# The output projection's start behind the last mLSTM head, and the order of the first loads

## The chip, the cores and the metric

The kernel runs on one core of a Trainium2 chip. The metric is the device time of one execution, in microseconds (us). The profile gives a trace of one execution: what each engine did and when, what it waited for, and the granted clock of TensorE. The engines are TensorE (PE in rows, its weight loads PEld), VectorE (DVE), ScalarE (ACT), GpSimd (POOL) and SyncE (SP), which here only issues DMAs.

## The reference

One step of a transformer-like layer for 512 prompt tokens and 8 x 4 sample tokens, 544 in all, in float32. Cut to what matters:

```python
def rmsnorm(x, g):
    y = x * lax.rsqrt(jnp.mean(x * x, axis=-1, keepdims=True) + EPS)
    return y * g
def swiglu(x, w_gu, w_down):
    g, u = jnp.split(x @ w_gu, 2, axis=-1)
    return (jax.nn.silu(g) * u) @ w_down
def mixer(h, ...):
    parts = split(h @ lw['w_in'])                  # queries, keys, values, gates, latents
    ha, (C, n, m) = mlstm_chunkwise(qa, ka, va, i_pre, logf, C0, n0, m0)   # 4 heads
    y_a = jax.nn.sigmoid(oa) * rmsnorm(ha, norm_h)
    y_b = ...                                      # attention over a paged latent cache, 8 heads
    merged = jax.nn.sigmoid(ga) * y_a + jax.nn.sigmoid(gb) * y_b
    return merged @ lw['w_out'], (ckv, kr, C, n, m)
def trunk_layer(x, ...):
    x = x + 0.5 * rmsnorm(swiglu(rmsnorm(x, g1), w_ffn1_gu, w_ffn1_down), g2)
    mix, state = mixer(rmsnorm(x, g3), ...)
    x = x + rmsnorm(mix, g4)
    x = x + 0.5 * rmsnorm(swiglu(rmsnorm(x, g5), w_ffn2_gu, w_ffn2_down), g6)
    return x, state
```

In each mLSTM head the state of every sample request is updated: `C_new = decay * C + sum over its tokens of a * v * k`.

## The kernel before

**Layout.** All activations are transposed: 128 partitions of features by 544 tokens, in two halves of 272, and 8 tiles of features. Six stages of matrix products run one after the other: gate and up of the first feed-forward ("gu1"), its down ("dn1"), the input projection ("in"), the output projection ("out"), and "gu2" and "dn2". A stage is cut into units; a unit is one column block of 128 outputs. A unit of "out" has 8 tiles of features, 3 terms and 2 halves, so 48 matmuls. The three terms come from splitting float32 into two rounded parts: x_hi w_hi + x_lo w_hi + x_hi w_lo.

**The way of a weight.** SyncE loads a unit of weights into one of two slots of `w_raw` (lines 425 to 451, and `in_unit` for "in" and the first two of "out"). ScalarE copies it to `w_hi` (`hi_part`, line 1248), VectorE subtracts to get `w_lo` (`lo_part`, line 1735) and raises `w_split`. TensorE waits for `w_split` and, where the unit reuses a PSUM bank (`acc[0]`, `acc[1]` in turn), for `acc_read`, which `take_y` (lines 1350 to 1357, square and copy of a finished unit on ScalarE) raises. SyncE may load a unit once the unit two before it has been split.

**Order.** Nothing is scheduled by a planner: each engine's program is written out by hand, and engines meet at semaphores. Each runs its own list strictly in order; SyncE's list of DMA issues too, so a DMA behind a waiting one isn't issued. `dense(n)` in the attention and head part draws n pieces of the input projection from a generator, which fills waits.

**The start.** `first_three` computes three units of "gu1" side by side, tile of x by tile of x: for each of the first tiles the step of the first unit and that of the second. `norm_in` makes x_hi and the square of each tile on ScalarE (lines 1292, 1297) and x_lo and the sum of squares on VectorE (lines 1801, 1809). The splits of the first two units (`hi_of_first`, `lo_of_first`) come ahead of `norm_in`.

**The last head.** The four mLSTM heads run in a loop over h. In a head, TensorE broadcasts row data (`head_first`, lines 1062 to 1066, read by ScalarE into `nmb` and `smp`), turns the keys (`head_keys`, lines 778 and 785), computes scores (`head_scores`) which VectorE weighs into `pt` (line 2192), then values (`head_values`, line 1091), which VectorE divides (`head_divide`, lines 2221 to 2226). `outputs(k)` is a small product of the attention branch (line 1135), which VectorE multiplies with a gate (line 2276); it shares PSUM banks with the values. In the last head (h = 3) there is no input projection left. In its place `first_outputs` (line 1151) draws the first two units of "out", computed side by side, through `ahead(n)`. `dense(1)` there turns the last values.

**The state.** `head_update(h, r)` computes for request r a product of 32 tokens by 257 columns on TensorE (line 1120) and adds it to the decayed state on VectorE (line 2233). For the last head these come at the end: r = 0 to 3, then the rest of the first two units, then r = 4 to 7, then the third unit of "out" (`dense_stage`, `unit`, line 620). SyncE, when the last update has been made, stores the state (`sC_out`, line 571), then `pC` (line 582), and then loads the fifth to eighth unit of "out" (line 432). The third and fourth are loaded before that.

**Space.** `y_mix`, the projection's output, overlaps the head's tensors, among them `vtok` (values), which the updates read. So ScalarE waits for the last update's product (`act.wait_ge(a_ready, ...)`) before `take_y` of the first unit. The projection's norm needs the function set natural_log_exp; ScalarE loads it (`preload_act_table_set`, line 1695) behind its last split of the merged input.

## Time and profile before

| | us |
|---|---|
| median of 3 runs | 1419.08 |
| lowest, highest | 1415.71, 1419.1 |
| profiled execution | 1418.16 |
| its span, first to last instruction | 1416.5 |
| TensorE busy | 1372.4 (97%) |
| VectorE busy | 673.4 (48%) |
| ScalarE busy | 462.7 (33%) |
| TensorE waits for x_lo (line 681), 16 times | 16.9 |
| of it before the first matmul | 10.1 |
| TensorE waits for the third unit of "out" (line 620) | 2.9 |

The busy time is read first: it says which engine the time goes by. Then the waits of that engine, since only they can be shortened without less work. The mean granted clock of TensorE in this execution is 0.992 of the full 2.4 GHz; the other level is 1.2 GHz.

### The profile page before, as it was taken

How to read it: one execution, taken by the hardware profiler on the slowest of the kernel's cores; microseconds unless marked ns; L12 is line 12 of the kernel's file. 1: busy time of each engine (PE TensorE's matmuls, PEld its weight loads, DVE VectorE, ACT ScalarE, POOL GpSimd, SP SyncE). 2: the span in 40 equal slices, each digit the busy share in tenths (PEclk: the TensorE clock that was granted, in tenths of full speed). 3: DMA queues.
4: the chain of work that ended last, by engine and by line, in shares of the span. 5: the costliest groups of instructions: out<-in, count | busy, mean ns of one | idle time of the engine just before them, and what ended most of it. 6: DMA issues, size and time to landing. Idle time of an engine off the chain costs nothing.

```text
span 1416.5 us, 30544 instructions
## 1 busy us (share of the span) xinstructions
PE 1372.4 (97%) x12105; PEld 1288.9 (91%) x12105; DVE 673.4 (48%) x1226; ACT 462.7 (33%) x811; POOL 144.6 (10%) x275
## 2 busy tenths in 40 slices
PE   7999999999999999999999999989899999999996
PEld 7999999999989978887789888779799999999995
DVE  5444444422267544554553556563844444442225
ACT  5222222322245243434442332233632222232221
POOL 0000000000002105555550000000000000000000
PEclk9999999999999999999999999999999999999998
DMA  4222222232235637777676134315132222233221
GB/s 153 90 89 89 89 88 86 95 103 82 97 125 202 203 94 218 234 212 217 204 221 227 40 111 151 107 46 196 54 96 81 86 87 87 89 106 102 83 82 64
DMA packets 80608, 173.05 MB, mean 122 GB/s; under 512 B 12089, under 2 KB 46906, under 8 KB 79098
## 3 DMA queue, kind: packets, MB, share of 16 engines
q1 hardware_dynamic: 72314, 154.87, 33.4%
q0 software_dynamic: 8192, 16.79, 4.1%
q8 instruction: 67, 1.10, 0.3%
q14 instruction: 35, 0.29, 0.1%
HBM read 157.55 MB, written 14.07 MB: 121 GB/s over the span
## 4 chain that ended last, share of the span: by engine, by line
PE 92%; DVE 5%; issue 1%; ACT 1%; DMA 0%; SPq 0%; DVEq 0%; ACTq 0%
PE acc L620 53%; PE acc L821 17%; PE acc L651 2%; PE acc L681 2%; PE bank_a L892 1%; PE bank_a L923 1%; PE acc L941 1%; PE acc L963 1%; PE acc L995 1%; PE bank_a L778 1%; PE acc L1091 1%; PE acc L967 1%; PE acc L778 1%; PE bank_a L927 1%; DVE tmp L1794 1%
## 5 line engine op out<-in xcount | busy, mean ns | idle before, releaser
L1735 DVE TENSOR_TENSOR w_lo<-w_raw,w_hi 128x1024 fp32r<-128x1024 f32 (+1 forms) x160 | 208.8, 1305 | 201.3 <-ACT w_hi L1248 197.6
L620 PE MATMUL acc<-x_hi,w_hi 128*128 128x272 f32 x1376 | 285.0, 288 | 2.9 <-DVE w_lo L1735 2.9
L620 PE MATMUL acc<-x_hi,w_lo 128*128 128x272 f32 x1376 | 284.0, 288 | 0.0
L620 PE MATMUL acc<-x_lo,w_hi 128*128 128x272 f32 x1376 | 283.6, 288 | 0.0
L1248 ACT ACTIVATE w_hi<-w_raw 128x1024 fp32r<-128x1024 f32 (+1 forms) x160 | 178.4, 1115 | 141.6 <-PE acc L620 76.0
L620 PEld LDWEIGHTS acc<-x_hi,w_hi 128*128 128x128 f32 x1376 | 215.3, 189 | 3.3 <-DVE w_lo L1735 3.3
L620 PEld LDWEIGHTS acc<-x_lo,w_hi 128*128 128x128 f32 x1376 | 216.1, 189 | 0.0
L620 PEld LDWEIGHTS acc<-x_hi,w_lo 128*128 128x128 f32 x1376 | 215.3, 189 | 0.0
L821 PE MATMUL acc<-x_hi,w_hi 128*128 128x272 f32 x656 | 199.5, 304 | 0.0
L821 PE MATMUL acc<-x_hi,w_lo 128*128 128x272 f32 x656 | 191.9, 292 | 0.0
L821 PE MATMUL acc<-x_lo,w_hi 128*128 128x272 f32 x656 | 191.7, 292 | 0.0
L417 POOL DMA_DIRECT2D pg<-in_lat x256 | 137.8, 538 | 199.9 <-issue 133.6
L1844 DVE TENSOR_TENSOR gt<-acc,rpre 128x544 f32<-128x544 f32 x82 | 59.4, 724 | 153.5 <-PE acc L620 153.5
L821 PEld LDWEIGHTS acc<-x_hi,w_hi 128*128 128x128 f32 x656 | 123.6, 188 | 9.4 <-issue 7.9
L821 PEld LDWEIGHTS acc<-x_lo,w_hi 128*128 128x128 f32 x656 | 123.7, 189 | 5.2 <-issue 4.7
L620 PE MATMUL acc<-h_hi,w_hi 128*128 128x272 f32 x616 | 127.0, 287 | 0.0
L821 PEld LDWEIGHTS acc<-x_hi,w_lo 128*128 128x128 f32 x656 | 123.5, 188 | 3.6 <-issue 3.6
L620 PE MATMUL acc<-h_hi,w_lo 128*128 128x272 f32 x616 | 126.7, 288 | 0.0
L620 PE MATMUL acc<-h_lo,w_hi 128*128 128x272 f32 x616 | 126.5, 287 | 0.0
L1347 ACT ACTIVATE h_hi<-sg 128x544 f32 (+1 forms) x44 | 29.0, 658 | 217.2 <-DVE sg L1850 217.1
L620 PEld LDWEIGHTS acc<-h_lo,w_hi 128*128 128x128 f32 x616 | 96.3, 188 | 0.0
L620 PEld LDWEIGHTS acc<-h_hi,w_lo 128*128 128x128 f32 x616 | 95.9, 189 | 0.0
(313 smaller groups left out, 1733.8 us busy)
## 6 DMA issues: line engine op xcount, KB each, us to landing
w_raw<-in_w_gu SPq DMA_DIRECT2D x88, 512.0 KB, 3.4
pg<-in_key_t SPq DMA_DIRECT2D x256, 96.0 KB, 2.6
w_raw<-in_w_dn SPq DMA_DIRECT2D x32, 704.0 KB, 4.0
w_raw<-in_w_in SPq DMA_DIRECT2D x44, 512.0 KB, 4.4
pg<-in_lat POOLq DMA_DIRECT2D x256, 64.0 KB, 2.8
g_mid<-sq SPq DMA_DIRECT2D x16, 272.0 KB, 3.5
st<-in_c SPq DMA_DIRECT2D x4, 1028.0 KB, 5.3
out_sC<-st SPq DMA_DIRECT2D x4, 1028.0 KB, 3.9
```

Source lines behind the costliest of these rows:

```text
L417: eng.dma_start(pg[c % 2][:, q, j, PAGE + ROPE:PGW], one(lat, page_of(eng, c, q, j)))\
L620: ins = nc.tensor.matmul(acc[pair][:, a, 0:HT], w[:, slot, n * P:(n + 1) * P], v[:, k, a * HT:(a + 1) * HT], start=first and n == 0 and te ...
L651: ins = nc.tensor.matmul(acc[pair][:, a, 0:HT], w[:, m, n * P:(n + 1) * P], v[:, k, HALF[a]], start=first and n == 0 and term == 0, stop=l ...
L681: ins = nc.tensor.matmul(acc[pair_of[j]][:, a, 0:HT], w, v[:, k, HALF[a]], start=k == 0 and term == 0, stop=k == KD - 1 and term == 2)
L778: ins = nc.tensor.transpose(b[0:c, at_col:at_col + r], src, ident[0:r, 0:r])
L821: ins = nc.tensor.matmul(acc[0][:, a, 0:HT], w[:, i % 2, k * P:(k + 1) * P], v[:, k, a * HT:(a + 1) * HT], start=k == 0 and term == 0, sto ...
L892: ins = nc.tensor.matmul(b[:], wp[:, k * 384 + m * P:k * 384 + (m + 1) * P], cq[:, k, 0:SEQ], start=k == 0, stop=k == 1)
L923: nc.tensor.matmul(b[:, 0:n], ql[:, h % 2, c * P:n], ckvT[:, 0:n], start=True, stop=False)
L1248: nc.scalar.activation(whi[:, slot, 0:tiles * P], raw[:, slot, 0:tiles * P], ACT.Copy)\
L1347: nc.scalar.activation(col(hhi, i * 2 + j // 2), sg[:, 1, :], ACT.Copy)\
L1735: nc.vector.tensor_tensor(wlo[:, slot, 0:tiles * P], raw[:, slot, 0:tiles * P], f32(whi[:, slot, 0:tiles * P]), ALU.subtract).then_inc(w_s ...
L1844: nc.vector.tensor_tensor(halves(gt[:, j % 2, :]), src, r, ALU.mult).then_inc(acc_read, 1)
```

## The change

It has four parts.

1. Start: the first load of x is issued ahead of the second weight unit's. The second unit's split moves behind the second tile of x, on ScalarE and on VectorE.
2. Begin of the last head: TensorE does `head_first` ahead of the turn of the last values; ScalarE and VectorE split the second unit of "out" at the head's begin and no longer in its middle.
3. End of the last head: the updates r = 4 to 7 come behind the third unit on TensorE and behind the fourth unit's split on VectorE. ScalarE no longer waits for them before `take_y`; `y_mix` begins where `pt` does, so it doesn't overlap `vtok`.
4. The table load comes behind the copy of the third unit.

SyncE's list is changed only at the start.

```diff
--- before.py
+++ after.py
@@ -235,6 +235,7 @@
         cursor[0] = Z_AT
         qk = put("qk", [P, 2, 2, T])
         vtok = put("vtok", [P, 2, NT + 1, 257])
+        PT_AT = cursor[0]
         pt = put("pt", [P, NT, SEQ])
         hn = put("hn", [P, NT + 1, DV])
         st = put("st", [P, NB * 257])
@@ -257,7 +258,7 @@
         ssr = put("ssr", [P, 4, 8])
         den = put("den", [P, 4])
         eb, hsq = [accq, tmp], rt
-        y_mix = at("y_mix", [P, KD, T], Z_AT + size([P, KD, T]))
+        y_mix = at("y_mix", [P, KD, T], PT_AT)
 
         def next_queries(h, late):
 
@@ -438,9 +439,10 @@
                 elif name == "gu1":
                     weight_units(name, 0, 1)
                     sp.dma_start(vecs[:], vecs_d).then_inc(vecs_landed, 16)
-                    sp.dma_start(raw[:, 1, 0:KD * P], w_gu1[1]).then_inc(w_landed[1], 16)
                     for j in range(4):
                         sp.dma_start(x[:, 2 * j:2 * j + 2, :], xT[:, 2 * j:2 * j + 2, :]).then_inc(x_landed[j], 16)
+                        if j == 0:
+                            sp.dma_start(raw[:, 1, 0:KD * P], w_gu1[1]).then_inc(w_landed[1], 16)
                         if j == 1:
                             weight_units(name, 2, 1)
                     sp.wait_ge(w_split, 2)
@@ -745,6 +747,9 @@
                             pe.wait_ge(raw_read, 1 if name == "gu1" else 3)
                         unit(4 * i + (u0 + j), j % 2, 0 if start and norm else 4 * i + (g0 + j), j % 2, xhi, xlo,
                              range(KD), True, True)
+                        if start and name == "out" and j == 2:
+                            for r in range(4, NB):
+                                head_update(HA - 1, r)
                 if n // 4 > 2:
                     trips(pe, n // 4, body)
                 else:
@@ -1168,10 +1173,10 @@
             pe.wait_ge(v_read, V.taken(f"o{HB - 1}"))
             for h in range(HA):
                 last = h == HA - 1
+                fill = 0 if last else 12
+                head_first(h)
                 if last:
                     dense(1)
-                fill = 0 if last else 12
-                head_first(h)
                 dense(fill)
                 head_keys(h)
                 dense(fill)
@@ -1223,8 +1228,6 @@
             for r in range(4):
                 head_update(HA - 1, r)
             ahead(2 * UNIT_MM)
-            for r in range(4, NB):
-                head_update(HA - 1, r)
             dense_stage("out", None)
             dense_stage("gu2", "f2pre")
             down("dn2", KF)
@@ -1295,6 +1298,8 @@
                     if n >= 2:
                         act.wait_ge(sq_added, n - 1)
                     nc.scalar.activation(sq[:, n % 2, cols], x[:, k, cols], ACT.Square).then_inc(sq_written, 1)
+                    if norm == "f1pre" and s == 1:
+                        hi_of_first(name, 1)
                     if s == 2 and second_half:
                         second_half()
                         inverse_half(POST[norm], rpost, D, 1)
@@ -1390,7 +1395,6 @@
             nc.scalar.preload_act_table_set(LOG_EXP)
             act.wait_ge(setup, 1)
             hi_of_first("gu1", 0)
-            hi_of_first("gu1", 1)
             act.wait_ge(vecs_landed, 16)
             norm_in("f1pre", V_F1PRE)
             gate_up("gu1", "f1pre", 0)
@@ -1660,10 +1664,13 @@
             act.wait_ge(rtok_scaled, 1)
             for h in range(HA):
                 last = h == HA - 1
+                fill = 0 if last else 12
+                if last:
+                    act.wait_ge(w_used, STAGE["out"][0])
+                    next_unit("out", 0, 0, KD)
+                head_first(h)
                 if last:
                     dense(1)
-                fill = 0 if last else 12
-                head_first(h)
                 dense(fill)
                 head_keys(h)
                 dense(fill)
@@ -1674,8 +1681,6 @@
                     head_decay(h, j)
                 dense(2 * fill)
                 if last:
-                    act.wait_ge(w_used, STAGE["out"][0])
-                    next_unit("out", 0, 0, KD)
                     for k in range(4):
                         split_merged(k)
                 dense(fill)
@@ -1692,12 +1697,11 @@
                 split_merged(k)
 
             u0, n, _, g0, _ = STAGE["out"]
-            nc.scalar.preload_act_table_set(LOG_EXP)
             for m in range(KD):
                 if m != 1:
                     next_unit("out", m // 4, m % 4 if m else 1, n)
                 if m == 0:
-                    act.wait_ge(a_ready, A.filled(f"u{HA - 1}{NB - 1}"))
+                    nc.scalar.preload_act_table_set(LOG_EXP)
                 if m < KD - 2:
                     n_ = SQ_ADDED["mpost"] + m
                     take_y(y_mix, m, m, u0 + m, n_, n_ % 2)
@@ -1809,6 +1813,8 @@
                             ins = nc.vector.tensor_tensor(accq[:, cols], accq[:, cols], sq[:, n % 2, cols], ALU.add)
                         ins.then_inc(sq_added, 1)
                     if fresh is None:
+                        if s == 2:
+                            lo_of_first(name, 1)
                         if s == 5:
                             lo_of_first(name, 2)
                     elif s == 2:
@@ -1884,7 +1890,6 @@
             nc.vector.tensor_scalar(vhalf[:, 0:8], vecs[:, V_F1POST:V_F1POST + 8], 0.5, None, ALU.mult)
             link(nc.vector.tensor_scalar(vhalf[:, 8:16], vecs[:, V_F2POST:V_F2POST + 8], 0.5, None, ALU.mult))
             lo_of_first("gu1", 0)
-            lo_of_first("gu1", 1)
             norm_in("f1pre", V_F1PRE)
             gate_up("gu1", "f1pre", 0)
             down("dn1", "f1post")
@@ -2293,6 +2298,7 @@
                 last = h == HA - 1
                 if last:
                     dense(1)
+                    next_unit("out", 0, 0)
                 fill = 0 if last else 12
                 head_first(h)
                 dense(2 * fill)
@@ -2304,7 +2310,6 @@
                 head_own(h)
                 dense(2 * fill)
                 if last:
-                    next_unit("out", 0, 0)
                     outputs(4)
                     split_merged(0)
                     split_merged(1)
@@ -2345,11 +2350,14 @@
             for k in (6, 7):
                 merge(k)
                 split_merged(k)
-            for r_ in range(NB):
+            for r_ in range(4):
                 head_update(HA - 1, r_)
             for m in range(KD):
                 if m != 1:
                     next_unit("out", m // 4, m % 4 if m else 1)
+                if m == 2:
+                    for r_ in range(4, NB):
+                        head_update(HA - 1, r_)
                 if m < KD - 2:
                     n_ = SQ_ADDED["mpost"] + m
                     sum_square(Y_SQUARES["mpost"] + m, n_, n_ % 2, m == 0)
```

The order of TensorE around the third unit, before. acc0 and acc1 in L1151 are the first two units, L1120 the updates r = 4 to 7, L620 on acc0 the third unit and on acc1 the fourth:

```order
L1151 MATMUL acc1<-x_lo_67,w_hi_50 128x272 x2
L1151 MATMUL acc1<-x_hi_66,w_lo_51 128x272 x2
L1120 MATMUL acc2<-vtok_117,akb_124 128x257 x2
L1120 MATMUL bank_a0<-vtok_117,akb_124 128x257
L1120 MATMUL bank_a1<-vtok_117,akb_124 128x257
L620 MATMUL acc0<-x_hi_66,w_hi_50 128x272 x2
...
L620 MATMUL acc0<-x_hi_66,w_lo_51 128x272 x2
L620 MATMUL acc1<-x_hi_66,w_hi_50 128x272 x2
```

And now (L1156, L1125 and L622 are the same instructions):

```order
L1156 MATMUL acc1<-x_lo_67,w_hi_50 128x272 x2
L1156 MATMUL acc1<-x_hi_66,w_lo_51 128x272 x2
L622 MATMUL acc0<-x_hi_66,w_hi_50 128x272 x2
...
L622 MATMUL acc0<-x_hi_66,w_lo_51 128x272 x2
L1125 MATMUL acc2<-vtok_117,akb_124 128x257 x2
L1125 MATMUL bank_a0<-vtok_117,akb_124 128x257
L1125 MATMUL bank_a1<-vtok_117,akb_124 128x257
L622 MATMUL acc1<-x_hi_66,w_hi_50 128x272 x2
```

The updates stand behind the third unit's 48 matmuls instead of ahead of them.

VectorE at the same place, before. L2289 is the last split of the merged input, L2233 the state updates, L1735 the splits of the third and later units, L1862 and L1865 the sums of squares of finished units:

```order
L2289 TENSOR_TENSOR x_lo_67<-olat_80,x_hi_66 128x544
L2233 SCALAR_TENSOR_TENSOR st_120<-st_120,smp_134,acc2 128x257 x2
L2233 SCALAR_TENSOR_TENSOR st_120<-st_120,smp_134,bank_a0 128x257
L2233 SCALAR_TENSOR_TENSOR st_120<-st_120,smp_134,bank_a1 128x257
L2233 SCALAR_TENSOR_TENSOR st_120<-st_120,smp_134,acc2 128x257 x2
L2233 SCALAR_TENSOR_TENSOR st_120<-st_120,smp_134,bank_a0 128x257
L2233 SCALAR_TENSOR_TENSOR st_120<-st_120,smp_134,bank_a1 128x257
L1735 TENSOR_TENSOR w_lo_51<-w_raw_49,w_hi_50 128x1024
L1862 COPY accq_57<-sq_56 128x544
L1865 TENSOR_TENSOR accq_57<-accq_57,sq_56 128x544
L1735 TENSOR_TENSOR w_lo_51<-w_raw_49,w_hi_50 128x1024
L1865 TENSOR_TENSOR accq_57<-accq_57,sq_56 128x544
```

And now:

```order
L2294 TENSOR_TENSOR x_lo_67<-olat_80,x_hi_66 128x544
L2238 SCALAR_TENSOR_TENSOR st_120<-st_120,smp_134,acc2 128x257 x2
L2238 SCALAR_TENSOR_TENSOR st_120<-st_120,smp_134,bank_a0 128x257
L2238 SCALAR_TENSOR_TENSOR st_120<-st_120,smp_134,bank_a1 128x257
L1739 TENSOR_TENSOR w_lo_51<-w_raw_49,w_hi_50 128x1024
L1868 COPY accq_57<-sq_56 128x544
L1871 TENSOR_TENSOR accq_57<-accq_57,sq_56 128x544
L1739 TENSOR_TENSOR w_lo_51<-w_raw_49,w_hi_50 128x1024
L2238 SCALAR_TENSOR_TENSOR st_120<-st_120,smp_134,acc2 128x257 x2
L2238 SCALAR_TENSOR_TENSOR st_120<-st_120,smp_134,bank_a0 128x257
L2238 SCALAR_TENSOR_TENSOR st_120<-st_120,smp_134,bank_a1 128x257
L1871 TENSOR_TENSOR accq_57<-accq_57,sq_56 128x544
```

The split of the third unit follows the first four updates; the other four follow the split of the fourth.

ScalarE there, before. L1657 is the copy of the merged input, L1248 the copy of a weight unit, L1356 and L1357 are `take_y`:

```order
L1657 ACTIVATE x_hi_66<-olat_80 128x544 x4
L1695 ACT_TABLE_LOAD
L1248 ACTIVATE w_hi_50<-w_raw_49 128x1024
L1356 ACTIVATE sq_56<-acc0 128x544
L1357 ACTIVATE y_mix_137<-acc0 128x544
L1356 ACTIVATE sq_56<-acc1 128x544
L1357 ACTIVATE y_mix_137<-acc1 128x544
L1248 ACTIVATE w_hi_50<-w_raw_49 128x1024
```

And now:

```order
L1661 ACTIVATE x_hi_66<-olat_80 128x544 x4
L1251 ACTIVATE w_hi_50<-w_raw_49 128x1024
L1704 ACT_TABLE_LOAD
L1361 ACTIVATE sq_56<-acc0 128x544
L1362 ACTIVATE y_mix_137<-acc0 128x544
L1361 ACTIVATE sq_56<-acc1 128x544
L1362 ACTIVATE y_mix_137<-acc1 128x544
L1251 ACTIVATE w_hi_50<-w_raw_49 128x1024
```

The table load changed places with the third unit's copy, and stands right ahead of the first `take_y`.

## Rows read from the trace of the kernel before

**Rows 1.** The page, busy us and share of the span for each engine:
```profile
PE 1372.4 (97%) x12105; PEld 1288.9 (91%) x12105; DVE 673.4 (48%) x1226; ACT 462.7 (33%) x811; POOL 144.6 (10%) x275
```

**Rows 2.** Chain (start, us, what), then timeline ([idle before <-what ended it]), first 16 us:
```profile
2.26 6.08 DMA x<-in_xT
...
6.58 1.06 ACT L1265 ACTIVATE w_hi<-w_raw 128x1024 fp32r<-128x1024 f32 x1 [1.09 <-DMA w_raw<-in_w_gu]
...
8.42 0.75 ACT L1292 ACTIVATE x_hi<-x,vecs 128x544 fp32r<-128x544 f32 x1 [0.79 <-DMA x<-in_xT]
...
9.07 0.64 ACT L1297 ACTIVATE sq<-x 128x544 f32<-128x544 f32 x1
...
7.67 1.29 DVE L1744 TENSOR_TENSOR w_lo<-w_raw,w_hi 128x512 fp32r<-128x512 f32 x2 [0.85 <-ACT w_hi L1265]
...
10.13 0.79 PE L681 MATMUL acc<-x_hi,w_hi 128*128 128x272 f32 x2 [10.13 <-DVE x_lo L1801]
...
14.80 0.61 PE L681 MATMUL acc<-x_lo,w_hi 128*128 128x272 f32 x2
...
15.26 0.41 PE L681 MATMUL acc<-x_hi,w_lo 128*128 128x272 f32 x2
```

**Rows 3.** Timeline of TensorE, last head (start us, us, engine, line, operation, count):
```profile
915.42 0.65 PE L778 MATMUL bank_a<-consts,qk 128*128 128x128 f32 x4 [0.32 <-ACT nmb L1606]
...
923.83 1.54 PE L1091 MATMUL acc<-vtok,pt 128*128 128x257 f32 x6 [1.26 <-DVE olat L2276]
```

**Rows 4.** Timeline of ScalarE and VectorE, last head:
```profile
914.77 0.60 ACT L1606 ACTIVATE nmb<-bank_a 128x512 f32<-128x512 f32 x1 [0.26 <-PE bank_a L1062]
...
922.11 1.23 DVE L1735 TENSOR_TENSOR w_lo<-w_raw,w_hi 128x1024 fp32r<-128x1024 f32 x1 [0.36 <-ACT w_hi L1248]
...
925.22 0.15 DVE L2221 COPY den<-acc 128x1 f32<-128x1 f32 x1
```

**Rows 5.** Windows: PE, PEld, DVE, ACT, POOL busy, PE clock, DMA share, GB/s:
```profile
912.50:913.50 1.00, 0.83 (x12) 0.58 (x12) 0.12 (x1) 0.00 (x0) 0.00 (x0) 1.00 0.33 131
```

**Rows 6.** Timeline of TensorE, end of the first two units and the third's begin:
```profile
954.78 0.49 PE L1120 MATMUL acc<-vtok,akb 32*128 32x257 f32 x2
...
958.36 0.82 PE L620 MATMUL acc<-x_hi,w_hi 128*128 128x272 f32 x2 [2.86 <-DVE w_lo L1735]
```

**Rows 7.** Timeline of ScalarE around both of its table loads:
```profile
949.92 1.28 ACT L1695 ACT_TABLE_LOAD   x1
...
953.45 1.06 ACT L1248 ACTIVATE w_hi<-w_raw 128x1024 fp32r<-128x1024 f32 x1 [2.24 <-PE acc L1151]
...
955.64 0.62 ACT L1356 ACTIVATE sq<-acc 128x544 f32<-128x544 f32 x1 [1.13 <-PE bank_a L1120]
...
1024.91 1.28 ACT L1337 ACT_TABLE_LOAD   x1
...
1026.20 0.66 ACT L1343 ACTIVATE sg<-gt 128x544 f32<-128x544 f32 x1
```

**Rows 8.** Chain of waits around the third unit, and a full-speed stretch of it:
```profile
955.53 1.64 DVE st L2233 x4
...
958.36 26.78 PE acc L620 x192
...
31.56 359.90 PE acc L620 x2892
```

**Rows 9.** Timeline of SyncE's DMA issues after the last head:
```profile
957.19 0.34 SPq L571 DMA_DIRECT2D out_sC<-st  x1
...
958.33 18.58 SPq L432 DMA_DIRECT2D w_raw<-in_w_out  x4
```

**Rows 10.** Windows, columns as in rows 5, behind the state's store:
```profile
958.00:963.50 5.50, 5.14 (x22) 5.14 (x23) 2.52 (x4) 0.75 (x1) 0.00 (x0) 0.50 1.08 335
...
963.50:966.50 3.00, 3.00 (x23) 3.00 (x23) 0.00 (x0) 0.00 (x0) 0.00 (x0) 0.89 0.73 266
```

## The prediction

> **What bounds the kernel now.** I read the page first: TensorE is busy for 1372.4 of 1416.5 us, so 44 us is all that it waits [rows 1]. Its waits come next. The longest of all are the 10.1 us before the first matmul [rows 2]; the longest for the split of a weight is one of 2.86 us [rows 6]. The other engines matter only where TensorE waits for them, so I read the places of the change one by one in the timeline. I call the eight units of the output projection first to eighth; the first two are computed inside the last head, the third is where the 2.9 us stand.
>
> **Part 1, the start.** Before, the first load of x is in place at 2.26 + 6.08 = 8.34 us, the load of the second weight unit, issued ahead of it, at 6.58, and TensorE starts at 10.13 [rows 2]. With the two loads exchanged x is in place at about 6.6. ScalarE needs 0.75 + 0.64 us for a tile of x, less 0.1 of overlap, 1.3 [rows 2]. So x_hi is there at 7.35, x_lo some 0.8 us later, and TensorE does the first unit's first step from 8.4 on, 1.7 us earlier. But its next instructions belong to the second unit, and that unit's split now comes behind two tiles of x on both engines: ScalarE reaches it at 6.6 + 2 x 1.3 = 9.2 and copies for 1.06 us, VectorE subtracts for 1.29 us [rows 2], done at 11.6. Before, the second unit's first step came right behind the first's: six matmuls, three pairs 0.46 us apart at the half clock of that stretch (14.80 to 15.26), so at 10.13 + 1.37 = 11.50. From here on all is as before, 0.1 us late. TensorE also sat at 1.2 GHz until 15.26, 5.1 us after its start [rows 2]. If the rise comes at the same moment it costs nothing; if it comes 5.1 us after the unbroken run at 11.6, 1.5 us more are run at half speed, 0.7 us. I take the middle. Sum: +0.4, between -0.2 and +0.9.
>
> **Part 2, the begin of the last head.** The matmuls of head_first go ahead of the turn of the last values, and so fill TensorE's wait before that turn. ScalarE, though, now has the second unit's copy ahead of nmb. It can't begin before its weight is in SBUF. That load is queued behind the next state and the gates; in the stretch 912.50 to 913.50 the queue still moves 131 GB/s [rows 5], so it is in place at about 913.6 (913.1 to 914.1). Copy 1.06 us, nmb 0.6 [rows 4]: TensorE can turn the keys at 915.3, where it was at 915.42 [rows 3]. VectorE, with the subtraction of 1.23 us ahead of nmd, is some 0.5 us late there, but ScalarE's ak and exponentials are not. So this half gives 0 (-0.3 to +0.8). The gain is further down: the same 1.23 us stood on VectorE at 922.11, right ahead of outputs(4), and TensorE waited 1.26 us for that product before 923.83 [rows 3, 4]. Now outputs(4) follows TensorE's own four matmuls; VectorE reaches its first division at 924.2, where it was at 925.22 [rows 4]. From there VectorE and TensorE alternate through the whole head, so the 1.0 us holds to its end (0.5 to 2.2). Everything up to the first unit's last matmul moves by -1.0.
>
> **Part 3, the third unit.** Before: TensorE ends the first two units at 954.78, does eight small matmuls, and waits until 958.36 [rows 6]. The chain is: second half of the updates on VectorE 1.64 us, then the split of the third unit, 1.2 us [rows 4, 8]. Both leave the path, and so does ScalarE's wait for the updates. What is late next? ScalarE copies the third unit at 953.45 (it waits for the first unit's matmuls) [rows 7], VectorE has it split 2.3 us later, at 955.75. But the third unit writes the bank of the first, which take_y(0) must have read, and now the table load stands ahead of take_y. Before it ran at 949.92 in 1.28 us of idle time, for nothing [rows 7]. Now: 953.45 + 0.96 + 1.28 = 955.7, square and copy 0.62 us each: 956.93. With part 2: 955.93, that is 2.4 us earlier than 958.36.
> The row behind the other table load shows no more than its length: the next activation starts at 1026.20, 1.28 us after that load's start at 1024.91, and the table load's own row says 1.28 [rows 7]. The Trainium skill, page "ScalarE: Activation LUTs", section "What ACT_TABLE_LOAD costs", puts about 1.38 us of drain on top. By it the third unit would begin 1.4 us later; the row speaks against it.
>
> **The clock in the third unit.** It ran at 1.2 GHz from its start to about 964: the mean is 0.50 over 958.00 to 963.50 and 0.89 in the stretch behind [rows 10]. Unit three to six take 26.78 us for 192 matmuls, where 2892 at full speed take 359.90, or 5.97 us a unit [rows 8]: 2.9 us more, of which I count 2.4 to 2.5 as clock. Before the fall there were 0.7 us of small matmuls and 2.9 us of nothing. Now 2.2 us of nothing lie between dense matmuls. I take it as kept: the unit ends at 955.93 + 5.97 = 961.9. If it is lost, at 964.3.
>
> **What comes instead.** The second half of the updates stands behind the third unit on TensorE (0.7 us, 961.9 to 962.6), and VectorE, waiting for it, does the four additions. SyncE stores the state only behind the last of them, and its queue is in order: state (1028 KB), pC (514 KB), then the load of the fifth unit. Before, the store went out at 957.19, pC behind it, and that load at 958.33, over 14 us ahead of the fifth unit's begin [rows 9]. Now the store goes 2.4 us after the updates begin (954.78 to 957.19), so at 964.35. How long does the load behind it take? Before, the queue moved 335 GB/s over 5.5 us and 266 over 3.0 [rows 10], 2.64 MB: the state, pC and two weight units, 2566 KB. The first of the two weights is complete when 2054 KB (2.10 MB) have gone, at about 964.5, and I allow 0.5 to 1.2 us more until the waiting engine sees it, an estimate. That is 7.8 to 8.5 us after the store's issue. Copy, subtraction and the steps between them add 2.4. So the fifth unit can begin 0.05 + 2.41 + 8.15 + 2.4 = 13.0 us after the third ends (12.4 to 13.9): at 974.9. TensorE has by then done 0.7 + 6.0 us of work and waits 6.3 us, from 968.6. Before, the fifth unit began two units ahead of the end of that run: 958.36 + 26.78 - 2 x 6.1 = 972.9. So it begins 2.0 us later than before, and the 2.4 us of part 3 are given back with more.
> After so long a wait the clock falls, as it did at 957 after less. Coming back cost 2.4 us there (5.6 us at half speed would be 2.8, the first stretch 2.4); I take 2.4 (1.5 to 3.0). The later loads are issued by TensorE's pace and stay ahead.
> The Trainium skill, page "DMA: Bandwidth & Descriptors", section "Queues, rings and completion order", says that copies of one issuer need not complete in order. If that let the weight past the stores, the second rival below would be right; the windows show the four transfers as one block and can't exclude it.
>
> **Sum.** +0.4 (start) + 2.0 (fifth unit, with all gains ahead of it in it) + 2.4 (clock after the wait) = +4.8 us. On the profiled execution, 1418.16, that is 1423.0; on the median of the runs, 1419.08, it is 1423.9. I say 1423.4. A measurement of this kernel can tell 0.3%, 4.3 us, from no change.
>
> **Rivals.**
> - Clock lost in the third unit too: it ends 2.4 us later, and store, load and fifth unit with it. +7.2, 1425.8. For it: 2.2 us of idle are not much less than the 2.9, with small matmuls ahead, that sufficed before [rows 6]; against: the 1.26 us at 923 did nothing to the clock, and these follow dense work [rows 3]. 28%.
> - Not slower: the load of the fifth unit passes the stores and is in place as fast as such a load is alone, 4.1 us after an issue 0.8 us behind the store. Then the fifth unit can begin 0.05 + 2.41 + 4.9 + 2.4 = 9.8 us after 961.9, at 971.7, 1.2 us earlier than before; with the clock term halved, since the wait is 3 us, +0.4 - 1.2 + 1.2 = +0.4, 1419.0. It decides as soon as the load is in place less than 5 us after the store's issue. 12%.
> - The drain behind the table load: 1.4 us more, 1424.8. 5%.
> - The change brings its gains without the wait, because the state's store does not hold the queue: 2.4 + 2.5 less 0.7 and 0.4, -3.8 or a little more, 1414.9. The order of SyncE speaks against it. 5%.
> - The forecast: 50%.
>
> **Range and chances.** The forecast reaches from 1419.5 (early load, last head 2.2 earlier, clock back soon) to 1426, the first rival to 1428.5. 1417.5 to 1428 takes in the second rival and leaves out under 2 in 10. Slower by over 0.3% (above 1423.3): 0.62 of the forecast, nearly all of the first and third: 0.62. Within: 0.33. Faster: the fourth, 0.05.
>
> **What would show it.** Start: first matmul near 8.4 us, then a gap to 11.6. Last head: no 1.26 us before the first values; TensorE's wait before the third unit near 2.2 us, ended by y_mix, not w_lo. Decisive: the store of the state some 2.4 us behind the third unit, the fifth unit's load right behind it, and a wait of 5 to 7 us at L622 with the clock at 0.50 after it. If that wait is under 3 us, I am wrong.

## The result, and the profile after

| | before | after |
|---|---|---|
| median of 5 runs each, us | 1418.48 | 1424.20 |
| lowest, highest | 1415.71, 1419.1 | 1422.33, 1424.64 |
| profiled execution | 1418.16 | 1422.33 |
| its span | 1416.5 | 1420.6 |

The ratio is 1.0041, with a 95% interval of 1.0031 to 1.0052: the changed kernel is 5.8 us slower (4.4 to 7.4). The two profiled executions differ by 4.2 us, so they show a little less than the medians do.

The first line of the page of the kernel after is to be compared with [rows 1]. TensorE's own work is the same, 1371.0 against 1372.4 us busy, and the time has gone into waiting. Under it are the longest waits of TensorE (what waited, for what, us in all, times, longest):

```profile
PE 1371.0 (97%) x12105; PEld 1287.5 (91%) x12105; DVE 673.6 (47%) x1226; ACT 462.6 (33%) x811; POOL 144.1 (10%) x275
```

```profile
PE acc L683 <- DVE x_lo L1805: 15.5, 16, 8.7
PE acc L622 <- DVE w_lo L1739: 6.2, 1, 6.2
PE acc L622 <- ACT y_mix L1362: 2.3, 1, 2.3
PE bank_a L640 <- DVE accq L1782: 2.1, 2, 1.7
PE acc L683 <- DVE w_lo L1748: 1.4, 1, 1.4
```

Before, the third unit had one wait of 2.9 us for its split weight. Now it has one of 2.3 us for `y_mix`, and a new one of 6.2 us for the split weight of the fifth unit stands behind it.

Where the new wait comes from is read in the chain of work that ended last of the kernel after (start, us, what):

```profile
952.22 1.28 ACT L1704
...
954.80 7.77 PE acc L622 x48
...
963.63 1.27 DVE st L2238 x3
...
965.84 7.31 DMA w_raw<-in_w_out
...
973.18 1.06 ACT w_hi L1251
974.26 1.24 DVE w_lo L1739
975.55 13.74 PE acc L622 x96
```

Behind the third unit's 48 matmuls and the held-back updates the chain leaves TensorE for 13 us: the additions on VectorE, the issue of the stores, the load of the fifth unit, its copy and its subtraction. These are the rows of TensorE, VectorE, SyncE and ScalarE there, kernel after, to be compared with [rows 6, 7, 9]:

```profile
962.50 0.49 PE L1125 MATMUL acc<-vtok,akb 32*128 32x257 f32 x2
...
963.23 0.88 DVE L2238 SCALAR_TENSOR_TENSOR st<-st,smp,acc 128x257 f32<-128x257 f32 x2 [5.35 <-PE acc L1125]
...
964.92 0.34 SPq L573 DMA_DIRECT2D out_sC<-st  x1
965.30 0.43 SPq L584 DMA_DIRECT2D out_pC<-pC  x1
965.84 11.97 SPq L433 DMA_DIRECT2D w_raw<-in_w_out  x4
...
973.18 1.06 ACT L1251 ACTIVATE w_hi<-w_raw 128x1024 fp32r<-128x1024 f32 x1 [9.43 <-DMA w_raw<-in_w_out]
...
975.55 0.82 PE L622 MATMUL acc<-x_hi,w_hi 128*128 128x272 f32 x2 [6.16 <-DVE w_lo L1739]
```

The store of the state waited for the additions. The load of the fifth unit stood behind it in SyncE's list and was issued at 965.84, where it was issued at 958.33 before [rows 9]. It needs nothing of the additions: it only needs the third unit's slot of `w_raw`, which was split by 953.4 here and by 958.3 in the kernel before. ScalarE had waited 9.43 us for it.

Against the kernel before, at marks that both have:

| mark | before | after | difference |
|---|---|---|---|
| first matmul | 10.13 | 8.69 | -1.44 |
| sum of squares of x on TensorE | 28.97 | 29.70 | +0.73 |
| first values of the last head | 923.83 | 923.04 | -0.79 |
| end of the first two units | 954.78 | 952.54 | -2.24 |
| begin of the third unit | 958.36 | 954.80 | -3.56 |
| begin of the fifth unit | 973.20 | 975.55 | +2.35 |
| end of the sixth unit | 985.14 | 989.29 | +4.15 |

(952.54 is the third unit's begin less its wait of 2.26. Before, the fifth unit's begin is 958.36 + 26.78 less two units of 5.97 [rows 8].) At the end of the sixth unit the difference is that of the whole spans, 4.1 us. So what lies behind this place adds nothing to it.

### The profile page after: what moved, and what is told of

It is laid out like the page before. It is cut to its first block, busy times and chain, and to the rows that moved or that the text cites. A ratio compares the mean times of both kernels' runs of the same rounds, so it can differ in the third digit from the quotient of the medians.

```text
span 1420.6 us, 30544 instructions
## 1 busy us (share of the span) xinstructions
PE 1371.0 (97%) x12105; PEld 1287.5 (91%) x12105; DVE 673.6 (47%) x1226; ACT 462.6 (33%) x811; POOL 144.1 (10%) x275
## 4 chain that ended last, share of the span: by engine, by line
PE 90%; DVE 6%; DMA 1%; issue 1%; ACT 1%; SPq 0%; DVEq 0%; ACTq 0%
PE acc L622 52%; PE acc L826 17%; PE acc L653 2%; PE acc L683 2%; PE bank_a L897 1%; PE bank_a L928 1%; PE acc L946 1%; PE acc L968 1%; PE acc L1000 1%; PE acc L1096 1%; DMA w_raw<-in_w_out 1%; PE bank_a L783 1%; PE acc L972 1%; PE bank_a L932 1%; PE acc L783 1%
## 5 line engine op out<-in xcount | busy, mean ns | idle before, releaser
L622 PE MATMUL acc<-x_hi,w_hi 128*128 128x272 f32 x1376 | 285.4, 289 | 8.4 <-DVE w_lo L1739 6.2
L622 PE MATMUL acc<-x_hi,w_lo 128*128 128x272 f32 x1376 | 283.9, 289 | 0.0
L622 PE MATMUL acc<-x_lo,w_hi 128*128 128x272 f32 x1376 | 283.8, 288 | 0.0
L622 PEld LDWEIGHTS acc<-x_hi,w_hi 128*128 128x128 f32 x1376 | 215.3, 189 | 9.2 <-DVE w_lo L1739 6.4
L622 PEld LDWEIGHTS acc<-x_lo,w_hi 128*128 128x128 f32 x1376 | 216.4, 189 | 0.0
L622 PEld LDWEIGHTS acc<-x_hi,w_lo 128*128 128x128 f32 x1376 | 215.4, 189 | 0.0
L622 PE MATMUL acc<-h_hi,w_hi 128*128 128x272 f32 x616 | 127.1, 287 | 0.0
L622 PE MATMUL acc<-h_hi,w_lo 128*128 128x272 f32 x616 | 126.6, 288 | 0.0
L622 PE MATMUL acc<-h_lo,w_hi 128*128 128x272 f32 x616 | 126.5, 287 | 0.0
L622 PEld LDWEIGHTS acc<-h_lo,w_hi 128*128 128x128 f32 x616 | 96.3, 188 | 0.0
L622 PEld LDWEIGHTS acc<-h_hi,w_lo 128*128 128x128 f32 x616 | 95.9, 188 | 0.0
```

The lines of the kernel that those rows point to most:

```text
L622: ins = nc.tensor.matmul(acc[pair][:, a, 0:HT], w[:, slot, n * P:(n + 1) * P], v[:, k, a * HT:(a + 1) * HT], start=first and n == 0 and te ...
```

## The experiments

Eleven kernels were run. Times in this section are medians and ratios to the kernel before, with 95% intervals; 0.3% is 4.3 us. The kernel before was run anew beside each group of them, and its median lay between 1416.3 and 1418.5 us. So kernels of different groups are compared by their ratios and not by their medians. The groups are `e1` to `e4`, `e5` to `e8`, `e9` and `e10`, and `e11`.

**The updates alone** (`e2_updates_alone`): the kernel before with part 3 only.

```diff
             ahead(2 * UNIT_MM)
-            for r in range(4, NB):
-                head_update(HA - 1, r)
             dense_stage("out", None)
...
+                        if start and name == "out" and j == 2:
+                            for r in range(4, NB):
+                                head_update(HA - 1, r)
```

> The kernel before with only the second half of the updates moved behind the third unit (and y_mix in its new place, without ScalarE's wait for them); start, last head's begin and table load as before. Queue theory: the third unit begins near 955.7 instead of 958.4, the wait before the fifth unit is there with 6 to 6.5 us; 1422 to 1424.5, slower than before by 0.2 to 0.4%. Start-and-head rival: faster than before, by the 2.7 us of the earlier third unit less 0.7, 1416.5.

Measured: 1422.98 us, ratio 1.0041 (1.0028 to 1.0055), the same as the whole change. Its timeline:

```profile
954.09 0.52 PE L621 MATMUL acc<-x_hi,w_hi 128*128 128x272 f32 x2 [0.98 <-DVE w_lo L1735]
...
962.69 0.34 SPq L572 DMA_DIRECT2D out_sC<-st  x1
...
963.62 11.83 SPq L433 DMA_DIRECT2D w_raw<-in_w_out  x4
...
970.81 1.06 ACT L1250 ACTIVATE w_hi<-w_raw 128x1024 fp32r<-128x1024 f32 x1 [9.29 <-DMA w_raw<-in_w_out]
...
973.17 0.82 PE L621 MATMUL acc<-x_hi,w_hi 128*128 128x272 f32 x2 [6.02 <-DVE w_lo L1735]
```

So part 3 alone makes a loss as large as that of the whole change. The third unit waits only 0.98 us here, for its split and not for `y_mix`, since the table load stands in its old place; the wait of 6 us before the fifth unit is there all the same.

**All but the updates** (`e3_no_updates`): the kernel after with the updates back behind the first two units, the reverse of the diff above.

> The changed kernel with the updates where they were (start, last head's begin and table load as changed). Queue theory: no wait before the fifth unit; the start costs 0.7 us, the head gives back about 1.5, the table load nothing since take_y waits for the updates anyway: 1417 to 1418.5, no difference from the kernel before. Start-and-head rival: 1424, as the changed kernel.

Measured: 1417.85 us, ratio 1.0004 (0.9993 to 1.0015). The third unit again waits 2.9 us for its split (begin 957.65) and no wait stands at the fifth. Parts 1, 2 and 4 together are worth nothing that a measurement of this kernel can tell. Part 4 can't cost anything here, since the third unit waits for its split and not for `y_mix`, as before.

**The loads first** (`e1_loads_first`): the kernel after, with the fifth and sixth unit's loads ahead of the store's wait.

```diff
                 if h == HA - 1:
                     weight_units("out", 2, 2)
+                    weight_units("out", 4, 2)
                 sp.wait_ge(a_read, A.taken(f"u{h}{NB - 1}"))
                 sp.dma_start(sC_out[h], st[:]).then_inc(st_out, 16)
...
             sp.dma_start(pC_out, pC[:]).then_inc(small_out, 16)
-            weight_stage("out", 4)
+            weight_units("out", 6, 2)
```

> The changed kernel, with SyncE's loads of the fifth and sixth unit of the projection issued ahead of its wait for the last state update (so ahead of the stores of the state and of pC); the seventh and eighth stay behind them. Queue theory (the store's wait holds the load): the wait of 6.2 us before the fifth unit goes, and with it the half clock behind it (3.5 us at half speed, 1.7 us); about 8 us less than the changed kernel, 1416, some 2 us under the kernel before. Rival, start and head (the loss comes from the exchanged loads at the start and from the copy at the last head's begin that waits for its weight): nothing changes, 1424. Rival, traffic (the 1.5 MB of stores slow the load whatever its place): the wait shrinks by the issue alone, 1 us, 1423.

Measured: 1415.04 us, ratio 0.9993 (0.9984 to 1.0003). By the two ratios that is 0.48% or 6.8 us (about 5 to 9) below the changed kernel; 8 were expected. Only the order of SyncE's list is different. Its longest waits of TensorE, among which the 6.2 us are no longer found, and its DMA issues:

```profile
PE acc L684 <- DVE x_lo L1806: 14.6, 14, 8.4
PE acc L623 <- ACT y_mix L1363: 2.3, 1, 2.3
PE bank_a L641 <- DVE accq L1783: 2.1, 2, 1.7
```

```profile
953.67 4.75 SPq L433 DMA_DIRECT2D w_raw<-in_w_out  x2
...
965.10 0.34 SPq L574 DMA_DIRECT2D out_sC<-st  x1
965.49 0.43 SPq L585 DMA_DIRECT2D out_pC<-pC  x1
966.87 6.45 SPq L433 DMA_DIRECT2D w_raw<-in_w_out  x2
```

The store goes out as late as in the changed kernel (965.10 and 964.92), and it costs nothing. It was not the late store that cost the time, but the load that stood behind it. This is the direct test of the forecast's main step.

**One store less ahead of the load** (`e4_pC_later`): the kernel after with `pC` stored behind the last four loads.

```diff
-            sp.dma_start(pC_out, pC[:]).then_inc(small_out, 16)
             weight_stage("out", 4)
+            sp.dma_start(pC_out, pC[:]).then_inc(small_out, 16)
```

> The changed kernel with the store of pC (514 KB) moved behind the loads of the fifth to eighth unit. A dose of the suspected cause: the load of the fifth unit then stands behind 1028 KB and not 1542 KB. Queue theory with the stores' own time in it: pC's transfer (2.3 us at the 224 GB/s of that stretch) and 0.4 us of issue leave the way, the wait falls from 6.2 to 3.6 us, 1421.5. If only the issue counts (the DMA engines work on all at once): 0.4 us, 1423.8. Start-and-head rival: 1424.

Measured: 1422.8 us, ratio 1.0040 (1.0026 to 1.0054), against 1.0041 of the changed kernel. But the wait did get shorter, in its timeline:

```profile
968.06 0.34 SPq L573 DMA_DIRECT2D out_sC<-st  x1
968.51 10.39 SPq L433 DMA_DIRECT2D w_raw<-in_w_out  x4
...
974.26 1.06 ACT L1251 ACTIVATE w_hi<-w_raw 128x1024 fp32r<-128x1024 f32 x1 [7.38 <-DMA w_raw<-in_w_out]
...
976.63 0.82 PE L622 MATMUL acc<-x_hi,w_hi 128*128 128x272 f32 x2 [4.10 <-DVE w_lo L1739]
```

With 514 KB less ahead of it the copy begins 6.20 us behind the state's store instead of 8.26, and the wait is 4.10 instead of 6.16 us, where 3.6 were expected. Of these 2.06 us, 0.47 are the earlier issue (0.45 us behind the store's issue and no longer 0.92); the other 1.59 are the load's own time, 5.75 us from its issue to the copy instead of 7.34. So `pC` ahead of the load was paid for. Whether the load stands behind it or shares the DMA engines with it isn't told apart. An estimate by the 4.1 us median of this load in the kernel before: some 3 of the 6.16 us are spent beside or behind the two stores, and the other 3 come from the late issue alone.

The 2.1 us don't show in the ratio, though its interval, some 2 us to either side, doesn't exclude them. The trace shows where half of them go. Here too the clock is down for 6.8 us, but a shorter wait holds less of that stretch: fifth and sixth unit take 14.8 us (976.63 to 991.40), and 13.7 in the changed kernel, so 1.0 us of the 2.1 is lost again. The profiled execution is the slowest of five and lost the full clock at three more places (the table further down).

**The table load back** (`e6_loads_table`): `e1_loads_first` with the table load ahead of the third unit's copy, as before.

```diff
+            nc.scalar.preload_act_table_set(LOG_EXP)
             for m in range(KD):
...
-                if m == 0:
-                    nc.scalar.preload_act_table_set(LOG_EXP)
```

> As e1 (fifth and sixth unit's loads ahead of the stores), and ScalarE's table load back in its old place behind the last split of the merged input. If the table load stands in the third unit's way, TensorE's wait of 2.3 us before that unit falls to 1.0 us and is ended by the split w_lo, not by y_mix; and it should keep the full clock there, which gives 1.3 us, or up to 3 with the clock, on e1: 1412 to 1414. Rival (the split is as late): no change.

Measured: 1412.22 us, ratio 0.9962 (0.9949 to 0.9975). By the ratios that is 0.31% or 4.4 us (about 2 to 7) below `e1_loads_first`. The third unit's begin in its timeline:

```profile
954.08 0.52 PE L623 MATMUL acc<-x_hi,w_hi 128*128 128x272 f32 x2 [0.97 <-DVE w_lo L1739]
```

The wait falls from 2.26 to 0.97 us, the length of the table load, and TensorE keeps its full clock over the third unit, where both the changed kernel and `e1_loads_first` ran 3.4 us of it at 1.2 GHz. 1.3 us of wait and 1.7 of clock are 3.0, within what the ratios give. Part 4, costed in the prediction as what is late next, was itself a loss once the updates were moved: a table load that had been free was put into the path.

**The start alone** (`e5_start_alone`): the kernel before with part 1.

```diff
-                    sp.dma_start(raw[:, 1, 0:KD * P], w_gu1[1]).then_inc(w_landed[1], 16)
                     for j in range(4):
                         sp.dma_start(x[:, 2 * j:2 * j + 2, :], xT[:, 2 * j:2 * j + 2, :]).then_inc(x_landed[j], 16)
+                        if j == 0:
+                            sp.dma_start(raw[:, 1, 0:KD * P], w_gu1[1]).then_inc(w_landed[1], 16)
```

> The kernel before with only the start changed (first load of x ahead of the second weight unit's, second unit's split behind the second tile of x). By the first comparison: TensorE starts near 8.7 us instead of 10.1, waits 1.4 us for the second unit's split, does its first step at 11.8 instead of 11.5, and reaches the sum of squares (the matmuls on bank_a near 29 us) 0.3 us later, or up to 2.2 us later where the rise of the clock falls late. Rival (an early start pays): it comes 1.4 us earlier there. The whole time is within 0.3% either way.

Measured: 1415.85 us, ratio 0.9992 (0.9981 to 1.0002), so between 2.7 us faster and 0.3 us slower. Its timeline shows the gap that was forecast, with the first matmul at 7.86 and the second unit's first at 10.96:

```profile
10.96 0.82 PE L682 MATMUL acc<-x_hi,w_hi 128*128 128x272 f32 x2 [1.40 <-DVE w_lo L1746]
```

The traces of all kernels speak against part 1. From the first matmul to the sum of squares took 18.8 us before, 17.9 in `e2_updates_alone`, 18.7 in `e10_head_alone` and 18.6 in `e11_all_old_start`, all with the old start; with the new one it took 21.0, 21.4, 21.6, 20.6, 21.2 and 21.6. What is won at the first matmul is lost again ahead of the sum, and more. That sum stood at 28.2 to 29.0 (four profiles, mean 28.6) with the old start and at 29.0 to 31.2 (six, mean 29.9) with the new. The first matmul itself moved between 7.7 and 9.7 us among the six kernels with the new start, so single profiles don't settle a term of 0.4 us, and the ratio only bounds it.

**TensorE's steps exchanged** (`e7_pe_start`): `e6_loads_table`, and TensorE does the first unit's second step ahead of the second unit's first, which fills the gap.

```diff
                 step(0, 0)
+                if name == "gu1":
+                    ready(1)
+                    step(0, 1)
...
                 step(1, 0)
-                ready(1)
-                step(0, 1)
+                if name != "gu1":
+                    ready(1)
+                    step(0, 1)
                 step(1, 1)
```

> As e6, and at the start TensorE does the first unit's second step ahead of the second unit's first. The x tile for it is ready near 9.8 us. Expected: the gap of 1.4 us before the second unit's split goes, the sum of squares near 28 us comes 1.4 us earlier than in e6, 0.7 us earlier than in the kernel before; in the time about 1 us less than e6. Rival (VectorE's pace of 1.33 us a tile of x sets the end of that stretch): no gain at the sum of squares.

Measured: 1411.52 us, ratio 0.9953 (0.9938 to 0.9969). The step of 0.09% from `e6_loads_table` is within the measurement's width. In the trace the gap of 1.40 us is gone and the sum of squares stands at 27.36 instead of 29.33.

**The head's begin alone** (`e10_head_alone`): the kernel before with part 2.

```diff
+                if last:
+                    act.wait_ge(w_used, STAGE["out"][0])
+                    next_unit("out", 0, 0, KD)
+                head_first(h)
                 if last:
                     dense(1)
```

> The kernel before with the second unit's copy and split moved to the last head's begin, and nothing else. By the forecast ScalarE's copy waits for its weight until about 914, the keys' turn on TensorE starts at 915.4 to 915.9, and the heads' values come some 1.0 us earlier than 923.83. By the rival, that the copy at the begin only moves the wait from the divide to the keys, they come at 923.5 or later. Either way the time is within 0.3% of the kernel before.

Measured: 1417.04 us, ratio 0.9998 (0.9987 to 1.0008). In its timeline:

```profile
913.45 1.06 ACT L1248 ACTIVATE w_hi<-w_raw 128x1024 fp32r<-128x1024 f32 x1 [3.92 <-DMA w_raw<-in_w_out]
...
915.05 0.66 PE L778 MATMUL bank_a<-consts,qk 128*128 128x128 f32 x4 [0.77 <-ACT nmb L1606]
...
922.49 1.54 PE L1091 MATMUL acc<-vtok,pt 128*128 128x257 f32 x6 [0.24 <-DVE olat L2277]
```

The head's first values come 1.34 us earlier than in [rows 3], 1.11 of it since the end of the input projection (911.62 here, 911.85 before). The 1.26 us for `olat` have become 0.24, while the wait before the keys' turn has grown from 0.32 to 0.77 us. The forecast of -1.0 stands, and the rival (no gain) is out.

**The copy behind the head's rows** (`e8_all`): `e7_pe_start`, and ScalarE and VectorE do `head_first` ahead of the second unit's copy and subtraction.

```diff
+                head_first(h)
                 if last:
                     act.wait_ge(w_used, STAGE["out"][0])
                     next_unit("out", 0, 0, KD)
-                head_first(h)
...
                 if last:
                     dense(1)
-                    next_unit("out", 0, 0)
                 fill = 0 if last else 12
                 head_first(h)
+                if last:
+                    next_unit("out", 0, 0)
```

> As e7, and in the last head ScalarE and VectorE split the second unit behind nmb and smp (head_first) instead of ahead of them, so that the load that lands near 914 holds neither. Expected: TensorE's wait of 1.2 to 1.4 us before the turn of the keys goes, and the one before the third score with it; the last head ends about 1 us earlier than in e7; with all parts 1410 to 1413, faster than before by 0.3 to 0.5%. Rival (ScalarE's copy only moves its microsecond to the exponentials): no gain on e7.

Measured: 1409.81 us, ratio 0.9944 (0.9930 to 0.9957). This is the fastest kernel of the study, 7.9 us (6.1 to 9.9) below the kernel before. The step of 0.09% from `e7_pe_start` alone is within the measurement's width. The two places of the study in its timeline:

```profile
919.45 1.54 PE L1101 MATMUL acc<-vtok,pt 128*128 128x257 f32 x6 [0.24 <-DVE olat L2285]
...
949.94 0.52 PE L623 MATMUL acc<-x_hi,w_hi 128*128 128x272 f32 x2 [0.97 <-DVE w_lo L1743]
```

TensorE turns the keys at 912.57 without a wait; one of 1.25 us for `pt`, 0.94 in the changed kernel, stays further on, against the expectation. The first values come 9.46 us behind the end of the input projection (909.99), where the changed kernel took 10.44. The span of this profile is 1406.3 us, and from 908 to 984 us the clock stays at its upper level.

**The fastest without the moved updates** (`e9_all_no_updates`): `e8_all` with the updates where the kernel before has them. The table load stands there in `e8_all` already, so the updates are the only difference.

> The best version so far (e8_all) with the twelve held-back state updates and the table load put back to their places of the kernel before. If moving the updates is worth its price once the queue of loads is free, the third unit waits some 2.9 us again for its split weight where the best version waits 0.97, and the time is 1.5 to 2.5 us above that version's 1409.8, at about 1412. The rival, that the updates hide nothing there that the weight's split doesn't set anyway, gives the same time as the best version within 0.7 us.

Measured: 1413.29 us, ratio 0.9969 (0.9959 to 0.9979), 0.25% or 3.5 us (about 1 to 6) above `e8_all`, where 1.5 to 2.5 were expected. The third unit begins after the old wait:

```profile
953.88 0.82 PE L622 MATMUL acc<-x_hi,w_hi 128*128 128x272 f32 x2 [2.87 <-DVE w_lo L1743]
```

From the end of the first two units to the third's begin it is 3.58 us (950.30 to 953.88), in `e8_all` 0.97; that is 2.6 us, and its third unit runs 3.4 us at half the clock besides, which costs up to 1.7. So moving the updates is right in itself, and worth some 3.5 us once the loads don't stand behind the store.

**The fastest with the old start** (`e11_all_old_start`): `e8_all` with the start of the kernel before, in SyncE, ScalarE, VectorE and TensorE.

> The best version so far (e8_all) with the start of the kernel before: first load of x behind the second weight unit's, the second unit's split at the begin, TensorE's steps in the old order. If the early x with TensorE's exchanged steps is worth what the traces of the start suggest, the first sum of squares comes 1.0 to 1.6 us later than the best version's 27.2 and the time is 1 to 2 us above its 1409.8, near 1411.3. The rival, that the moment at which the first loads land varies by more than the start's order is worth, gives a time within 0.7 us of 1409.8.

Measured: 1410.96 us, ratio 0.9956 (0.9942 to 0.9970). The intervals of this kernel and of `e8_all` overlap; the ratios differ by 0.12%, 1.7 us, with some 2.7 us to either side. The sum of squares stands at 28.15 instead of 27.23. Early x with the exchanged steps is worth about 1 us by the trace; the times can't tell it from nothing.

## Why the forecast held, and which steps of it didn't

**The order of SyncE.** This step decides, and it held in each of its terms. The forecast had the store's issue 2.41 us behind the updates' begin; it was 2.42 (962.50 to 964.92). It had the load ready 8.15 us after the store's issue; ScalarE's copy began after 8.26 (964.92 to 973.18). It had the fifth unit 13.0 us behind the third's end; it was 13.05. It had a wait of 6.3 us; it was 6.16. `e2_updates_alone` shows that part 3 alone makes the loss, and `e1_loads_first` that the order of SyncE's list is the cause and not the late store itself.

**The stores ahead of the load.** Behind the store's issue the DMA engines have no pause; 1.95 MB are moved by 972. Windows of the kernel after, columns as in [rows 5]:

```profile
965.00:968.00 3.00, 3.00 (x27) 3.00 (x26) 0.53 (x1) 0.00 (x0) 0.00 (x0) 1.00 0.77 315
968.00:972.00 4.00, 1.39 (x12) 1.17 (x10) 0.00 (x0) 0.00 (x0) 0.00 (x0) 1.00 0.98 251
```

The second rival had a load that passes the stores. It landed 7.3 us after its issue and over 8 behind the store's, where that rival wanted less than 5, and taking the 514 KB of `pC` from ahead of it made it usable 2.06 us sooner. The Trainium skill, page "DMA: Bandwidth & Descriptors", section "Queues, rings and completion order", allows copies of one issuer to complete out of order. That may be so, but no run here shows a gain from it.

**The clock in the third unit.** Here the forecast took one of two cases and got a part of the other. It said that 2.2 us of idle between dense matmuls would keep the clock. Windows of the kernel after show that it fell, for half as long as before [rows 10]; the first rival had the fall, with its full price of 2.4 us:

```profile
955.00:958.50 3.50, 3.50 (x17) 3.50 (x17) 1.95 (x2) 1.62 (x3) 0.00 (x0) 0.51 0.02 5
...
972.50:979.00 6.50, 3.45 (x15) 3.46 (x16) 3.09 (x3) 3.03 (x4) 0.00 (x0) 0.51 0.48 168
```

The third unit took 7.70 us to its end (954.80 to 962.50), not 5.97. The 1.7 us didn't show in the sum, since nearly as much went the other way. The kernel before ran at half speed from 947 to 950 and this execution of the changed one didn't, so that from the first values to the end of the first two units it took 29.50 us instead of 30.95. That is 1.45 us. The forecast knew nothing of it; it is luck that the two nearly cancel. The third unit was to end at 962.3 (961.9 and the start's 0.4) and ended at 962.50.

**The clock after the wait.** The second row above is the fall after the 6.16 us. The forecast was 2.4 us for coming back, between 1.5 and 3.0. Fifth and sixth unit took 13.74 us where two units at full speed take 11.94: 1.8 us. The term was read from the third unit of the kernel before, which came back later (5.6 us after its begin; here at 979, 3.5 us after).

**What the third unit waits for.** Right in kind and size: 2.26 us, ended by `y_mix`, and not by the split. The rows of ScalarE, kernel after, as forecast from [rows 7]:

```profile
952.22 1.28 ACT L1704 ACT_TABLE_LOAD   x1
953.52 0.62 ACT L1361 ACTIVATE sq<-acc 128x544 f32<-128x544 f32 x1
954.04 0.62 ACT L1362 ACTIVATE y_mix<-acc 128x544 f32<-128x544 f32 x1
```

The square begins 1.30 us after the table load does. The drain of 1.38 us that the third rival took from the Trainium skill ("ScalarE: Activation LUTs", "What ACT_TABLE_LOAD costs") isn't there. What the forecast missed is that the swap was a loss by itself: it subtracted 1.28 us from the gain without asking what its absence would give, and `e6_loads_table` shows 3.0 us by the trace, 4.4 by the ratios.

**The last head.** Forecast -1.0; `e10_head_alone` measures -1.11, and the changed kernel -1.54 (from 911.85 to 923.83 before, from 912.60 to 923.04 after). The clock fell in this stretch in the kernel before and not in the changed one. Against `e2_updates_alone` and `e5_start_alone`, which have the old head without a fall and take 11.52 us, the gain of the changed kernel is 1.08. The load that ScalarE's copy waits for was forecast in place by 914.1 at the latest and came at 914.8; two rows of the kernel after:

```profile
914.87 1.06 ACT L1251 ACTIVATE w_hi<-w_raw 128x1024 fp32r<-128x1024 f32 x1 [4.36 <-DMA w_raw<-in_w_out]
...
916.47 0.66 PE L783 MATMUL bank_a<-consts,qk 128*128 128x128 f32 x4 [1.22 <-ACT nmb L1610]
```

So the wait before the keys' turn grew from 0.32 [rows 3] to 1.22 us. The turn, forecast 0, was 1.05 us late, of which 0.75 is the later end of the input projection (3.57 us behind that end before, 3.87 after); the 0.3 left are inside the bounds given. VectorE's first division started at 924.47; 924.2 was forecast.

**The start.** Forecast +0.4, between -0.2 and +0.9; this trace has +0.73 at the sum of squares. The first matmul at 8.69 (8.4 forecast) and the gap before 11.79 (11.6) are as described. The forecast read the half clock of this stretch from the pace of the matmuls, pairs 0.46 us apart and then 0.25; the granted clock of the profile's windows reads 1.00 there in both kernels, so the pace is all that shows it. It rose at 16.0 to 16.4, where it rose at 15.3 before: between the forecast's two cases, 15.3 and 16.7. By the runs of `e5_start_alone` the term is -1.1 us (-2.7 to +0.3); by the traces it is rather above 0. The size stays open.

**The sum.** +4.8 forecast on the profiled execution, +4.2 measured there. It is made of a fifth unit 2.35 us late, where 0.4 for the start and 2.0 were forecast, and 1.8 us of clock instead of 2.4. The 2.0 rest on 6.1 us a unit for the kernel before; with the 5.97 of [rows 8] they are 1.7. The medians differ by 5.7 us, 0.9 more than the sum.

## What to carry to other kernels

When work is moved back in time, look at every in-order list that waits for it, and at what stands behind that wait and does not need it: here a store's wait held back a load that the kernel before had issued nearly 15 us ahead of its use, and a third unit begun 3.56 us earlier was followed by a new wait of 6.16 us and 1.8 us of lost clock. The cure moves one line, so that what is needed first is issued ahead of the wait. A free instruction (a table load in idle time) that a change puts on the path should be costed both ways, since leaving it where it was may be worth more than the change.

## What the runs showed of the hardware

**The granted clock fell at different places from kernel to kernel, with the same work there.** The stretches at 1.2 GHz between 908 and 984 us, their lengths summed from the mean clock in windows of 1 us of each profile, and the idle times of TensorE before the third unit:

| kernel | wait before the third unit | stretches at half clock (begin near, us long) |
|---|---|---|
| before | 2.86 | 916, 3.4; 947, 3.4; 957, 6.8 |
| after | 2.26 | 955, 3.4; 972, 6.8 |
| `e1_loads_first` | 2.26 | 956, 3.4 |
| `e2_updates_alone` | 0.98 | 970, 6.8 |
| `e3_no_updates` | 2.87 | 957, 3.4 |
| `e4_pC_later` | 2.26 | 918, 3.4; 948, 3.4; 959, 3.4; 976, 6.8 |
| `e5_start_alone` | 2.87 | none |
| `e6_loads_table` | 0.97 | 945, 3.4 |
| `e7_pe_start` | 0.97 | 915, 3.4; 945, 3.4 |
| `e8_all` | 0.97 | none |
| `e9_all_no_updates` | 2.87 | 943, 3.4; 954, 3.4 |
| `e10_head_alone` | 2.87 | 916, 3.4; 946, 3.4; 957, 3.4 |
| `e11_all_old_start` | 0.97 | none |

In or behind the 2.3 or 2.9 us of idle before the third unit the clock fell in seven of eight profiles, and not in `e5_start_alone`, which idled as long as the kernel before. At an idle time of 0.97 us there it fell in none of five. In the waits of 4.1 to 6.2 us before the fifth unit it fell each time (three profiles), for 6.8 us, the wait's own part counted in; at the 2.86 us of the kernel before it fell for 6.8 us too. In the last head, with the same instructions, it fell in some profiles and not in others. Full and half clock in the same stretch, first the kernel before and then `e5_start_alone`, windows:

```profile
958.50:961.50 3.00, 3.00 (x14) 3.00 (x15) 2.02 (x3) 0.25 (x1) 0.00 (x0) 0.50 0.99 369
```

```profile
958.50:961.50 3.00, 3.00 (x26) 3.00 (x25) 0.05 (x1) 0.00 (x0) 0.00 (x0) 1.00 1.12 263
```

14 matmul records against 26 in 3 us. One stretch of 3.4 us is worth up to 1.7 us, so one profile carries some microseconds of this that no edit made. A term of less than 2 us has to be held against that, and a single profile doesn't settle it. Why the fall spares one execution and not another isn't shown by these runs.

**A wait of TensorE can hide most of a fall.** In the last head of the kernel before the fall at 916 cost 0.46 us, not 1.7: from the end of the input projection to the first values it took 11.98 us (911.85 to 923.83), and 11.52 in `e2_updates_alone` (912.10 to 923.62), which has the same head and no fall there. The waits for `pt` and `olat` were 1.08 us longer in the latter (2.81 against 1.73 us), since TensorE came to them sooner.
